# Latent keys computed with tokens in the partitions, and turned back by transposes

## The edit

- The 48 products that made the keys (weights stationary, 256 tokens moving) become 12 (128 tokens of the latent stationary, the key columns of 8 heads moving, 512 columns). The result has tokens in the partitions.
- Only the key columns of the unit (1024 of 2048) are split into high and low parts.
- ScalarE squares and copies two banks of 512 instead of four banks of 64 x 512; VectorE sums the squares. The rotary part, raw and rotated, is turned by two transposes, and its squares are summed by ScalarE.
- VectorE multiplies by the factors while the tokens are in the partitions; 16 transposes turn the keys back, and ScalarE copies them out with the gain.
- The 16 column sums, the spreading of factors by transposes and the eight products of VectorE that followed go. The first logits that need a key are now asked for at pair 4 instead of pair 3.

```diff
 ScalarE
-            A(sqk[64:96, :, :], kr[64:96, 0:1, :].broadcast_to([32, HEADS, T]), ACT.Square).then_inc(sem("kr_sq"), 1)
...
-            def keys_evac(j):
...
-                A(sqk[0:64, hs, :], src, ACT.Square)
-                A(kb[0:64, hs, :], src, ACT.Copy, scale=col("kb", 0, 0, 64)).then_inc(sem("uk_ev"), 1)
+            def keys_copy(t):
...
+                src = ps[1 + t][:, :].rearrange("p (h c) -> p h c", c=64)
+                hs = slice(HEADS * t, HEADS * t + HEADS)
+                A(ksq[:, hs, :], src, ACT.Square)
+                A(ktok[:, hs, 0:64], src, ACT.Copy).then_inc(sem("uk_ev"), 1)
+            def rope_copy():
+                act.wait_ge(sem("krt_mm"), 1)
+                src = ps[5][:, 384:512].rearrange("p (s c) -> p s c", s=2)
+                for t in range(2):
+                    A(krt_sq[:, t, :], src[:, t, 0:32], ACT.Square, accum_out=rs[:, 16 + t:17 + t])
+                A(krt, src[:, :, 32:64], ACT.Copy).then_inc(sem("krt"), 1)
+            def keys_evac(j):
+                act.wait_ge(sem("kt_mm"), j + 1)
+                A(kb[0:96, 2 * j:2 * j + 2, :], two(ps[4 - j % 2][0:96, :]), ACT.Copy, scale=gkb[0:96, :]).then_inc(sem("kb_n"), 1)
...
-            keys_evac(0)
+            keys_copy(0)
             softmax_exp(0)
-            for j in range(1, 4):
-                keys_evac(j)
+            keys_copy(1)
             probs_copy(0)
             softmax_exp(1)
             heads_hi(0)
+            rope_copy()
...
             for i in range(2, 4):
                 probs_copy(i - 1)
                 softmax_exp(i)
                 heads_hi(i - 1)
+                if i == 3:
+                    keys_evac(0)
+                    keys_evac(1)
                 if i in SHARED:
                     normalise_second(i)
...
             for i in range(4, 6):
...
+                if i == 4:
+                    keys_evac(2)
+                    keys_evac(3)
 VectorE
-            def keys_norm(j):
-                dve.wait_ge(sem("sk_bc"), j + 1)
...
+            def keys_sums():
+                dve.wait_ge(sem("uk_ev"), 2)
+                link(V.reduce_sum(ms[:, 32:48], ksq, AX))
+            def keys_factor():
+                dve.wait_ge(sem("krt"), 1)
...
+            def keys_norm():
+                dve.wait_ge(sem("sk_fac"), 1)
+                f = rh[:, 32:48].unsqueeze(2)
+                count(V.tensor_tensor(ktok[:, :, 0:64], ktok[:, :, 0:64], f.broadcast_to([P, 16, 64]), ALU.mult))
+                for t in range(2):
...
             logits_row(1)
-            dve.wait_ge(sem("sk_stats"), 1)
-            factor_input("sk", ps[KEYS_BANK][:, 0:16], 32, 16, 0)
             rotary()
+            keys_sums()
             normalise(1)
             heads_lo(0)
-            dve.wait_ge(sem("uk_ev"), 4)
-            dve.wait_ge(sem("sk_fac"), 1)
-            V.tensor_copy(kxB, rh[:, 32:48].unsqueeze(2).broadcast_to([P, 16, 96])).then_inc(sem("sk_kx"), 1)
+            keys_factor()
 
             logits_row(2)
             ahead(U_UK)
             normalise(2)
             heads_lo(1)
-            keys_norm(0)
+            keys_norm()
...
-            keys_norm(1)
-            keys_norm(2)
-            keys_norm(3)
 TensorE
-                if p >= 3:
-                    pe.wait_ge(sem("kb_n"), 2 * min(p - 2, 4))
+                if p >= 4:
+                    pe.wait_ge(sem("kb_n"), 2 if p == 4 else 4)
...
+                if p == 1:
+                    pe.wait_ge(sem("krt"), 1)
...
+            def keys_turned(half):
+                pe.wait_ge(sem("k_n"), 1)
+                pe.wait_ge(sem("head_l"), 16 + 4 * half)
+                for j in (2 * half, 2 * half + 1):
...
+                            last = nc.tensor.transpose(ps[4 - j % 2][0:96, hh * T + t * P:hh * T + (t + 1) * P],
+                                                       ktok[:, HEADS * t + 2 * j + hh, :], ident)
...
-            for h in range(HEADS):
...
-                    last = mm3(ps[b][:, (h % 2) * T:(h % 2 + 1) * T], U_UK % SLOTS, (2 * h + k) * P, 6 + k, k == 0, k == 1)
+            for t in range(2):
...
+                    mm(ps[b][:, :], xh[:, 6 + k, xs], wh, start=k == 0, stop=False)
+                    mm(ps[b][:, :], xl[:, 6 + k, xs], wh, start=False, stop=False)
+                    last = mm(ps[b][:, :], xh[:, 6 + k, xs], wl, start=False, stop=k == 1)
...
                     if blk == 8:
                         pv(n)
-                        if n:
-                            keys_bc(n - 1)
+                        if n == 0:
+                            rope_turned()
+                        if n == 2:
+                            keys_turned(0)
...
-                    if (n, blk) == (0, 4):
-                        keys_stats()
...
                 pv(3 + n)
-                keys_bc(2 + n)
+                if n == 0:
+                    keys_turned(1)
```

More of the change, by code:

```diff
@@ L53 @@
 UNITS = U_F2 + 2 * PAIRS2
-KEYS_BANK = (U_UQ + 2) % RING
 OUT_PARTS = ((0, 0, 4, 0), (0, 4, 4, 1), (1, 0, 4, 2), (1, 4, 2, 7), (1, 6, 2, 3))
@@ L258, in build_blocks @@
         half_s = sb("half_s", [P, 4])
+        gkb = sb("gkb", [P, 1])
         nti = sb("nti", [P, 32], I32)
@@ L266, in view, with keys_part @@
             return work[:, at * T:(at + tiles) * T].rearrange("p (n t) -> p n t", t=inner)
+        def keys_part(v):
+            return v[:, U_UK % SLOTS, :].rearrange("p (n c) -> p n c", c=P)[:, :, 0:64]
         def col(name, k=0, a=0, b=P):
@@ L341, in build_blocks @@
         c8, sqc, yc = view(32, 8), view(48, 8), view(64, 8)
-        qb, kb, qsw, sqq, sqk = view(48, 8), view(56, 8), view(64, 8), view(72, 8), view(32, 8)
-        kxB = view(32, 6, 96)
+        qb, kb, qsw, sqq = view(48, 8), view(56, 8), view(64, 8), view(72, 8)
+        ktok, ksq = view(32, 6, 96), view(56, 4, 64)
+        krt, krt_sq = (work[:, 87 * T + a:87 * T + a + 64].rearrange("p (s c) -> p s c", s=2) for a in (128, 192))
+        krope = view(47, 1)
         ms, rh = (nt[:, 2 * i:2 * i + 2, :].rearrange("p a n -> p (a n)") for i in range(2))
@@ L490, in split_hi @@
                 act.wait_ge(sem(f"raw_in{slot}"), 16 * (u // SLOTS + 1))
-                A(whi[:, slot, :], raw[:, slot, :], ACT.Copy).then_inc(sem("hi_ready"), 1)
+                hi, full = (keys_part(v) if u == U_UK else v[:, slot, :] for v in (whi, raw))
+                A(hi, full, ACT.Copy).then_inc(sem("hi_ready"), 1)
             def ahead(u):
@@ L812, in _ @@
             act.wait_ge(sem(f"evac{U_KR % RING}"), FILLS[U_KR][U_KR % RING] + 1)
-            act.wait_ge(sem("act_lo"), before("lo", "c") + 4)
-            A(sqk[64:96, :, :], kr[64:96, 0:1, :].broadcast_to([32, HEADS, T]), ACT.Square).then_inc(sem("kr_sq"), 1)
             ahead(U_KR)
@@ L853, in heads_hi @@
                 A(xh[:, 8 + p, :], ps[HEADS_BANK[p]][:, 0:T], ACT.Copy).then_inc(sem("head_mh"), 1)
-            def keys_evac(j):
-                if j < 3:
-                    act.wait_ge(sem("uk_mm"), j + 1)
+            def keys_copy(t):
+                if t == 0:
+                    act.wait_ge(sem("uk_mm"), 1)
                 else:
                     filled(U_UK)
-                src = ps[(U_UK + j) % RING][0:64, :].rearrange("p (h t) -> p h t", h=2)
-                hs = slice(2 * j, 2 * j + 2)
-                A(sqk[0:64, hs, :], src, ACT.Square)
-                A(kb[0:64, hs, :], src, ACT.Copy, scale=col("kb", 0, 0, 64)).then_inc(sem("uk_ev"), 1)
+                src = ps[1 + t][:, :].rearrange("p (h c) -> p h c", c=64)
[11 more added lines that the diff above has]
+                A(kb[0:96, 2 * j:2 * j + 2, :], two(ps[4 - j % 2][0:96, :]), ACT.Copy, scale=gkb[0:96, :]).then_inc(sem("kb_n"), 1)
             def queries_evac(j):
@@ L977, in split_lo @@
                 dve.wait_ge(sem("hi_ready"), u + 1)
-                V.tensor_tensor(wlo[:, slot, :], raw[:, slot, :], whi[:, slot, :].bitcast(F32), ALU.subtract)\
+                lo, full, hi = (keys_part(v) if u == U_UK else v[:, slot, :] for v in (wlo, raw, whi))
+                V.tensor_tensor(lo, full, hi.bitcast(F32), ALU.subtract)\
                     .then_inc(sem("lo_ready"), 1)
@@ L1531, in _ @@
             link(V.tensor_tensor(gqk[:, :], col("qa"), col("ka"), ALU.mult))
+            link(V.memset(gkb[:, :], 1.0))
+            link(V.tensor_copy(gkb[0:64, :], col("kb", 0, 0, 64)))
             dve.wait_ge(sem("pos_in"), 16)
@@ L1572, in _ @@
             dve.wait_ge(sem("bias_in"), 16)
-            def keys_norm(j):
-                dve.wait_ge(sem("sk_bc"), j + 1)
[L1577 to L1581, removed]
+            def keys_sums():
[3 more added lines that the diff above has]
+                dve.wait_ge(sem("krt"), 1)
+                link(V.tensor_scalar(rs[:, 16:18], rs[:, 16:18], 96 * EPS, None, ALU.add))
+                for t in range(2):
+                    m = ms[:, 32 + HEADS * t:32 + HEADS * (t + 1)]
+                    ins = V.tensor_scalar(m, m, rs[:, 16 + t:17 + t], 1.0 / 96, ALU.add, ALU.mult)
```

(50 more changed lines are left out.)

## The program it belongs to

```
kv = einsum('bsr,re->bse', rms_norm_2(c_kv, ckv_norm_g), w_ukv).reshape(b, s, 8, 128)
k_nope, vb = kv[..., :64], kv[..., 64:]
kb = concatenate([k_nope, broadcast(k_rope, (b, s, 8, 32))], axis=-1)
kb = rms_norm_2(kb, knorm_b_g)            # mean of squares over 96
kb = concatenate([kb[..., :64], apply_rope(kb[..., 64:], positions)], axis=-1)
logits = einsum('bqhd,bkhd->bhqk', qb, kb) * scale
```

## Baseline

| what | before |
| --- | --- |
| time, median of 3 (lowest to highest) | 826.28 us (825.95 to 826.38) |
| profiled execution: its own time / its span | 827.37 us / 825.5 us |
| busy in the span: TensorE, VectorE, ScalarE, GpSimd | 816.0, 589.0, 467.2, 112.1 us |
| granted TensorE clock, mean | 0.999 |
| busy from 560 to 638 us: TensorE, VectorE, ScalarE, GpSimd | 76.44, 66.02, 56.70, 30.59 us |

### Profiler output for the unedited kernel

How to read it: one execution, slowest core, us unless ns; L and a number is a source line. 1 busy time by engine, 2 the same in 40 slices (tenths; PEclk the granted TensorE clock), 3 DMA queues, 4 the chain that set the end, 5 groups by cost and what they waited for, 6 DMA issues and landing times.

```text
span 825.5 us, 15630 instructions
## 1 busy us (share of the span) xinstructions
PE 816.0 (99%) x6834; PEld 740.6 (90%) x6834; DVE 589.0 (71%) x746; ACT 467.2 (57%) x592; POOL 112.1 (14%) x76
## 2 busy tenths in 40 slices
PE   8999999999999999999999999999999999999998
PEld 6999988999999998888888799998898888888886
DVE  5868994985967587666666687688887875566653
ACT  6679774654443574444544575467676654444442
POOL 0102780660000000000000000000661000000000
PEclk9999999999999999999999999999999999999999
DMA  8744453443544555555555555464231565556541
GB/s 307 287 164 160 162 181 114 155 160 130 182 163 151 215 195 179 183 198 187 178 197 203 181 183 200 160 205 153 104 104 52 204 204 195 175 193 203 196 161 52
DMA packets 23828, 143.94 MB, mean 174 GB/s; under 512 B 2722, under 2 KB 4786, under 8 KB 7376
## 3 DMA queue, kind: packets, MB, share of 16 engines
q1 hardware_dynamic: 22576, 139.47, 49.3%
q0 software_dynamic: 1040, 3.43, 1.2%
q10 hardware_dynamic: 144, 0.04, 0.0%
HBM read 141.87 MB, written 1.06 MB: 173 GB/s over the span
## 4 chain that ended last, share of the span: by engine, by line
PE 49%; DVE 2%; ACT 2%; issue 0%; POOL 0%
PE ps L2113 5%; PE ps L2106 5%; PE ps L2021 5%; PE ps L2022 5%; PE ps L2020 5%; PE ps L1731 4%; PE ps L1732 4%; PE ps L1733 4%; PE ps L2111 3%; PE ps L2108 3%; PE ps L1757 1%; DVE wlo L978 1%; PE ps L1762 1%; PE ps L1758 1%; PE ps L2278 1%; PE ps L1797 0%
## 5 line engine op out<-in xcount | busy, mean ns | idle before, releaser
L978 DVE TENSOR_TENSOR wlo<-raw,whi 128x2048 fp32r<-128x2048 f32 x128 | 293.8, 2297 | 70.9 <-ACT whi L491 69.6
L491 ACT ACTIVATE whi<-raw 128x2048 fp32r<-128x2048 f32 x128 | 244.5, 1913 | 127.7 <-DMA raw<-w 127.6
L1731 PE MATMUL ps<-xx,whi 128*128 128x256 f32 x856 | 246.7, 288 | 0.0
L1732 PE MATMUL ps<-xx,whi 128*128 128x256 f32 x856 | 242.1, 283 | 0.0
L1733 PE MATMUL ps<-xx,wlo 128*128 128x256 f32 x856 | 242.1, 283 | 0.0
L1731 PEld LDWEIGHTS ps<-xx,whi 128*128 128x128 f32 x856 | 164.0, 192 | 2.0 <-DVE wlo L978 0.5
L1732 PEld LDWEIGHTS ps<-xx,whi 128*128 128x128 f32 x856 | 164.1, 192 | 0.2
L1733 PEld LDWEIGHTS ps<-xx,wlo 128*128 128x128 f32 x856 | 164.0, 192 | 0.0
L2020 PE MATMUL ps<-whi,xx 128*128 128x512 f32 x216 | 84.1, 390 | 0.0
L2021 PE MATMUL ps<-whi,xx 128*128 128x512 f32 x216 | 84.1, 389 | 0.0
L2022 PE MATMUL ps<-wlo,xx 128*128 128x512 f32 x216 | 84.0, 389 | 0.0
(11 more groups left out here) (281 smaller groups left out, 1121.4 us busy)
## 6 DMA issues: line engine op xcount, KB each, us to landing
raw<-w SPq DMA_DIRECT2D x128, 1024.0 KB, 4.9
raw<-w SPq DMA_DIRECT2D x8, 256.0 KB, 6.1
x<-xT SPq DMA_DIRECT2D x4, 256.0 KB, 5.9
raw<-w SPq DMA_DIRECT2D x2, 512.0 KB, 8.9
work<-bias_scratch POOLq DMA_DIRECT2D x1, 1024.0 KB, 7.5
out<-x SPq DMA_DIRECT2D x3, 256.0 KB, 2.4
work<-lnr POOLq DMA_DIRECT2D x1, 512.0 KB, 5.7
work<-sgw POOLq DMA_DIRECT2D x1, 512.0 KB, 6.4
```

The source lines that it names most:

```text
L491: A(whi[:, slot, :], raw[:, slot, :], ACT.Copy).then_inc(sem("hi_ready"), 1)
L978: V.tensor_tensor(wlo[:, slot, :], raw[:, slot, :], whi[:, slot, :].bitcast(F32), ALU.subtract)\
L1731: mm(out, hi, xh[:, tile, :], start=start, stop=False, skip_group_check=skip)
L1732: mm(out, hi, xl[:, tile, :], start=False, stop=False, skip_group_check=skip)
```

## Timing with the edit

The kernel needs nearly the same time, 0.23% more.

| what | before | after |
| --- | --- | --- |
| time, median (lowest to highest) | 826.29 us (825.58 to 827.12), 20 runs | 828.10 us (826.52 to 830.77), 20 runs |
| ratio, 95% interval | | 1.0023 (1.0016 to 1.0030) |
| the profiled execution: its own time / its span | 827.37 / 825.5 us | 827.33 / 825.5 us |
| TensorE instructions | 6834 | 6672 |

The kernel became 1.8 us slower; 825.2 us was forecast.

A forecast was written before the change was run, and what follows sets the result against it. The prediction saw TensorE nearly full, but the chain of waits passing to VectorE and ScalarE between 583 and 607 us. Terms 1.2 less, 0.8 more, 0.5 less, 0.4 more, 0.6 less: about 1.1 less, 825.2 us, range 823.0 to 827.0.

The forecast's parts named there:

- About 4 us less: TensorE in the attention stage: keys' products 3.0 us less and column sums 1.18 us gone, little of it on the path.
- will wait there: Ahead of the first turn of probabilities: TensorE, done with the keys 3 us sooner, waits for the normalising.
- 1.2 us less for the column sums: TensorE in the attention stage: the 16 column sums of the keys' squares go, and their 1.18 us count.
- 0.8 us more for the wait on the rotary part: A new wait for the turned rotary part behind VectorE's rotation, costing perhaps 0.8 us.
- 0.5 us less for the logits of pair 3: They no longer wait for the keys' product ending at 592.89, but VectorE normalises ahead of them: 0.5 us less.
- 0.4 us more for the two copies on ScalarE: At 599.19 us, two copies of turned keys, about 0.7 us each, stand ahead of ScalarE's chain, costing perhaps 0.4 us.
- 0.6 us less by later slack on VectorE: Later in the chain: slack on VectorE worth some 0.6 us less.
- The way to the other side: Copies wait for pair 2's output and transposes, pushing ScalarE back 2 us from 599.19: 828 us; slower had chance 0.14.

## Review

### Why the prediction was wrong

The forecast was 825.2 us, a gain of 1.1 us; measured were 828.10 us against 826.29, a loss of 1.8 us.

**The main cause** is that the 4 us of work taken from TensorE gave back almost nothing, while two things that the change brought cost time. One: ScalarE's two copies of turned keys stand on the path, and the stretch from the turn of pair 2 (the transposes of its probabilities) to pair 3's product with the values took 13.31 us instead of 12.31, with a full clock. Two: TensorE, emptier, waits longer, and behind one of the waits its clock fell from 1.00 to 0.50, which cost 0.2 us in one place and 1.5 us in another.

The sizes are read from eight profiled executions: one of the kernel before, two of the changed kernel, five of variants. From the first logits to pair 6's product with the values the kernel before took 67.67 us. The changed kernel with 18 products that nobody reads put into three waits of TensorE kept its clock at 1.00 and took 68.36 us, so the change loses 0.7 us by itself: 0.2 us less up to pair 2's turn, 1.0 us more from there to pair 3's product with the values, 0.1 us less behind it. The changed kernel took 68.55 us in a trace where the clock fell at 573 us and 69.90 us in one where it fell at 593 us. The measured loss of 1.8 us lies between these two, 0.9 and 2.2 us.

The times agree, with less force. With the three waits filled the kernel took 827.51 us, 1.0012 times (1.0004 to 1.0021) the kernel before, where the change alone took 1.0023 times (1.0016 to 1.0030). With the two copies cut to 16 of 256 tokens as well it took 826.84 us, 1.0004 times (0.9995 to 1.0013), not to be told from before. These intervals overlap, so the split of the 1.8 us is the traces' and not the times'. That the clock falls in nearly every execution is inferred: the mean granted clock was 0.998 in 18 of the 20 runs of the changed kernel and 0.999 or 1.000 in all 49 of the kernel before, and the 1.7 us of full clock that each of its two traces lost are 0.002 of 825 us; how often it falls at which place is not known.

Term by term, the forecast was 0.9 us less up to pair 2's turn, 0.4 us more for the copies and 0.6 us less behind them, 1.1 us less. With a full clock these were 0.2 us less, 1.0 us more and 0.1 us less, 0.7 us more; the fall of the clock, for which the sum had no term, comes on top.

Point by point:

- "About 4 us less" of TensorE's work, and that little of it counts: right. The 512-column products stood 0.23 us apart. Leaving out half of the keys' products in the kernel before, 2.9 us of work, gave 825.88 us against 826.12, no gain that the times can show, and 0.4 us by the trace.
- TensorE "will wait there" ahead of the first turn: right, it waited 2.46 us. The prediction took this wait to be free. That is the step that failed for one part of the loss: the clock fell behind a wait, and the sum had no term for it. Where it fell at 573 us, the chain passed to VectorE at 583 us, and 68.55 us stood against 68.36 with the waits filled, 0.2 us. Where it fell at 593 us it was on the chain and cost 1.5 us (69.90 us, and 69.86 with only the first wait filled, against 68.36).
- 1.2 us less for the column sums, 0.8 us more for the wait on the rotary part, 0.5 us less for the logits of pair 3, together 0.9 us less up to pair 2's turn: it was 0.2 us where the clock stayed up (26.91 us behind the first logits against 27.13). Here the sum lacks GpSimd. With the waits filled, pair 2's logits did reach VectorE 0.9 us sooner (16.66 us behind the first logits against 17.54). But GpSimd's power for the keys' factors, some 3 us long, now began 3.9 us later (15.71 us against 11.83), and the queries' rotation, queued behind it, 0.9 us later (18.71 us against 17.77). VectorE's small product of 128 x 4 values then took 0.89 us instead of 0.33, a later one of 128 x 128 values took 1.31 us instead of 0.27, and each ended within 0.1 us of an instruction of GpSimd: 1.6 us. All six traces of the change and its variants show this, in one of two forms: where the clock fell at 573 us, which by itself took back the 0.9 us, the small product took 1.26 and 1.30 us and the later one no longer than before. Where the later product was held, TensorE's wait ahead of the query sums, if nothing filled it, was 1.5 us, else 0.9 us; the fall at 593 us came behind that longer wait. All this is read from timelines; no run isolated it. VectorE and GpSimd in the kernel before, and in the changed kernel with the three waits filled (first logits at 566.75 and 565.88 us):

```profile
578.58 3.01 POOL L459 TENSOR_TENSOR nt<-nt,half_s 128x16 f32<-128x16 f32 x1 [50.13 <-DVE nt L1427]
584.29 1.39 DVE L1442 SCALAR_TENSOR_TENSOR work<-ps,nt,work 128x128 f32<-128x128 f32 x4 [0.73 <-PE ps L2278]
584.52 1.28 POOL L467 TENSOR_TENSOR work<-work 32x512 f32<-32x512 f32 x1 [2.93 <-ACT work L875]
...
586.76 0.33 DVE L1453 TENSOR_SCALAR work<-work 128x4 f32<-128x4 f32 x1
...
590.70 0.27 DVE L1461 TENSOR_SCALAR work<-work 128x128 f32<-128x128 f32 x1
```

```profile
581.59 2.92 POOL L465 TENSOR_TENSOR nt<-nt,half_s 128x16 f32<-128x16 f32 x1 [54.31 <-DVE nt L1613]
582.54 1.39 DVE L1468 SCALAR_TENSOR_TENSOR work<-ps,nt,work 128x128 f32<-128x128 f32 x4 [1.04 <-PE ps L2320]
584.59 1.28 POOL L473 TENSOR_TENSOR work<-work 32x512 f32<-32x512 f32 x1
585.02 0.89 DVE L1479 TENSOR_SCALAR work<-work 128x4 f32<-128x4 f32 x1
...
589.33 1.42 POOL L476 TENSOR_TENSOR work<-work 32x512 f32<-32x512 f32 x1
589.52 1.31 DVE L1487 TENSOR_SCALAR work<-work 128x128 f32<-128x128 f32 x1
```

- 0.4 us more for the two copies on ScalarE: the mechanism was right, the size was not. The stretch grew by 1.0 us. The prediction put the copies at 0.7 us each and charged 0.4 us of the 1.4. They took 1.19 us together, and in the kernel before ScalarE had been idle for only 0.15 us at that place (its copy ended at 599.04 us, 598.68 plus 0.36, and its normalising began at 599.19), so there was hardly a wait for them to fill. With the waits filled VectorE was ready at 598.14 us (its reciprocals, 597.97 plus 0.17) and ScalarE's normalising began about 1 us later, behind the copies. With the copies cut to 16 of 256 tokens the stretch took 12.78 us instead of 13.31, so half of the 1.0 us is the copies' length; in the rest the chain runs through the eight transposes that turn the keys (1.03 us), which the copies wait for.
- 0.6 us less by later slack on VectorE: it was 0.1 us (28.13 us against 28.23 from pair 3's to pair 6's product with the values). From pair 3's product on TensorE leads most of the chain, and the transposes that left one place came back in another: eight (1.01 us) behind pair 3's product instead of four (0.57 us).
- The way to the other side that the prediction named, copies that wait for pair 2's output and push back ScalarE by 2 us, to 828 us, is part of what happened: they pushed it back by 1.0 us. That its 828 us was met is luck, since the clock, which it did not have, made up the rest.

### What to carry to other kernels

Work taken from an engine that looks full is worth only what the chain of waits gives back: here 2.9 us of products were left out of the kernel before and the time did not move beyond its noise, because TensorE then waited 2.2 us for VectorE and ScalarE. Ask also what the emptied engine does with its time: a wait on TensorE isn't free if the clock falls behind it, and the same fall (1.7 us of full clock) cost 1.5 us where TensorE led the chain and 0.2 us where it did not. And when work moves to another engine, or only to another time, look at what stands behind it in that engine's fixed order and at what it has itself to wait for, not only at the engine's sum, which hardly changed here (57.25 to 55.74 us of ScalarE from 560 to 640 us).

### What the runs showed of the hardware that was not expected

- The same kernel's clock fell at different waits. In two profiled executions (the change, and the change with short copies) it fell at 573 us behind a wait of 2.5 us; in another trace of the change a wait of 2.5 us at the same place left it at 1.00, and it fell at 593 us behind a wait of 1.5 us. The mean granted clock of an execution suggests that a fall is the rule: 0.998 in 18 of the 20 runs of the changed kernel, 0.999 or 1.000 in all 49 runs of the kernel before and in all 11 with the three waits filled. The change's times are spread over 4.3 us, those of before in the same comparison over 1.5 us. The page on TensorE's clock in the Trainium skill ("TensorE: Matmul & The Clock Gate", section "What's actually happening") says that one kernel shows differing numbers of slow matmuls from run to run, which it says of the kernel's start; here the place differed, while the two traces of the change lost the same 1.7 us of full clock.
- A product of VectorE on 4 values in each partition took 1.26 us in the first trace of the change, four times as long as before, while GpSimd ran, and ended within 0.03 us of GpSimd's instruction (587.09 and 587.06 us). The Trainium skill, "SBUF — State Buffer", section "Who interferes with whom", says that a tensor_scalar can enter a mode that uses the pair of ports shared with GpSimd, and that whichever of the two issues first holds the pair for its whole instruction while the other is blocked; that GpSimd's instruction began first (585.78 against 585.83 us) and that both ended together agrees. The two rows of that trace:

```profile
585.78 1.28 POOL L474 TENSOR_TENSOR work<-work 32x512 f32<-32x512 f32 x1
585.83 1.26 DVE L1479 TENSOR_SCALAR work<-work 128x4 f32<-128x4 f32 x1
```
